# The last expert group in quarters, and the last norm split over TensorE, ScalarE and VectorE

### What is the reference?

```python
def hierarchical_moe(h, ...):
    ...
    for gi in range(N_GROUPS):
        hid = (jax.nn.silu(jnp.einsum("td,edf->tef", t, expert_w_gate[gi]))
               * jnp.einsum("td,edf->tef", t, expert_w_up[gi]))
        hid = hid * combine[:, gi, :, None].astype(hid.dtype)
        y = y + jnp.einsum("tef,efd->td", hid, expert_w_down[gi])
    return y.reshape(b, l, d)

def second_block(...):
    ...
        ffn = hierarchical_moe(h, ...)
        h = layer_norm_2(DEEPNORM_ALPHA * h + ffn, ln2_g[i], ln2_b[i])
    return h[:, N_META:]
```

### Which lines change?

For the last group only, the hidden rows are multiplied, turned and copied back in two halves of 128 columns. The down products run in quarters of 256 columns, each into a PSUM bank of its own, and ScalarE copies all four quarters. TensorE takes down 0, down 1, scatter 0, scatter 1, down 2, down 3, scatter 2, scatter 3.

In the last norm VectorE keeps token tile 0. For token tile 1 it multiplies the sums by the gain, TensorE brings the result to PSUM with the identity, adds by a product over two rows (minus the mean and the standard deviation against the rows of gain and shift, which a new transfer brings to SBUF), and ScalarE scales by the reciprocal deviation. The stores alternate between the tiles.

```diff
@@ -1411,6 +1411,11 @@
         LATE = NP - 5
         GAINS_AT = (3, 4, 5, 6)
         last_row = [arena(n, 512) for n in (0, 512, 1312, 5408)]
+        mean_dev = arena(1296, 2)
+        dev_rows = sm2[0:2, 0:P]
+        QUARTER_BANK = (0, 1, 3, 2)
+        AFTER_LN5 = ln_count(5, 1)
+        SPARE_UNIT = GATE[GROUPS_E[-2][1]]
         extra_slot = [arena(6944 + CH * n, CH) for n in range(WHOLE - RING)]
         combB = arena(1824, 2, NT)
         eg_s = rowB[:, 0, 0, :].rearrange("p (a b) -> p a b", a=2)
@@ -1475,6 +1480,26 @@
                 pe_dense(pe, mm)
                 for q in range(4):
                     last_gains(q)
+            pe.wait_ge(S.ln_v, AFTER_LN5 + 1)
+            pe.wait_ge(S.gains_v, 4)
+            mm(b_(0), C("ident"), X[:, 1, 0:512], start=True, stop=False)
+            keep_warm(2, 1)
+            pe.wait_ge(S.ln_v, AFTER_LN5 + 4)
+            pe.wait_ge(S.ln_s, AFTER_LN5 + 1)
+            nc.tensor.transpose(psum[0:2, 3, 0:P], mean_dev, C("ident")).then_inc(S.gains, 1)
+            pe.wait_ge(S.ln_v, AFTER_LN5 + 5)
+            mm(b_(1), C("ident"), X[:, 1, 512:1024], start=True, stop=False)
+            pe.wait_ge(S.ln_s, AFTER_LN5 + 3)
+            pe.wait_ge(S.in_meta, 32)
+            for half in range(2):
+                mm(b_(half), dev_rows, gain_and_shift()[:, half * 512:(half + 1) * 512], start=False, stop=True)\
+                    .then_inc(S.gains, 1)
+
+        def gain_and_shift():
+
+            words, a, b = parts(SPARE_UNIT)[0]
+            assert b - a >= 2
+            return words[0:2, 0:DM]
 
         def pe_gathered(pe, mm, keep_warm, last_gains):
 
@@ -1557,6 +1582,13 @@
                                                C("ident"))
                 last.then_inc(S.cT, 1)
 
+            def last_turn():
+
+                pe.wait_ge(S.cTv, NP - 1)
+                for f in range(2):
+                    pe.wait_ge(S.eu, NP + f)
+                    nc.tensor.transpose(psum[:, 3 - f, 0:P], hp[:, f * P:(f + 1) * P], C("ident")).then_inc(S.cT, 1)
+
             def scatter(p):
                 pe.wait_ge(S.sel, p + 1)
                 pe.wait_ge(S.yv, 2 * (p + 1))
@@ -1566,30 +1598,41 @@
                                   yg[:, half * 512:(half + 1) * 512], start=(p == 0), stop=False)
                 last.then_inc(S.sct, 1)
 
-            def last_scatter(half):
-                p = NP - 1
-                pe.wait_ge(S.sel, p + 1)
-                if half == 0:
-                    pe.wait_ge(S.xgv, 2 * NP + 1)
-                else:
-                    pe.wait_ge(S.yv, 2 * NP - 1)
+            def last_scatter(q):
+                half, cols = q // 2, slice((q % 2) * 256, (q % 2) * 256 + 256)
+                pe.wait_ge(S.sel, NP)
+                pe.wait_ge(S.yv, 2 * (NP - 1) + q + 1)
                 for t in range(T):
-                    mm(b_(4 + 2 * t + half), scat[p % 2][:, t * P:(t + 1) * P],
-                       yg[:, half * 512:(half + 1) * 512], start=False, stop=True).then_inc(S.sct, 1)
-
-            def down(p, halves=(0, 1)):
+                    last = mm(b_(4 + 2 * t + half)[:, cols], scat[(NP - 1) % 2][:, t * P:(t + 1) * P],
+                              yg[:, q * 256:(q + 1) * 256], start=False, stop=bool(q % 2))
+                    if q % 2:
+                        last.then_inc(S.sct, 1)
+
+            def last_down(q):
+
+                group = GROUPS_E[NP - 1]
+                w = P // len(group)
+                half, lo = q // 2, (q % 2) * 256
+                if q % 2 == 0:
+                    landed_wait(pe, DOWN[group[q]])
+                for f in range(2):
+                    pe.wait_ge(S.cTv, NP + f)
+                    for i, e in enumerate(group):
+                        c = f * P + i * w
+                        last = mm(psum[i * w:(i + 1) * w, QUARTER_BANK[q], 0:256], turned[(NP - 1) % 2][:, c:c + w],
+                                  block_of(DOWN[e], 4 * (e % 2) + 2 * half + f)[:, lo:lo + 256],
+                                  start=(f == 0), stop=(f == 1))
+                last.then_inc(S.d_mm, 1)
+
+            def down(p):
 
                 group = GROUPS_E[p]
                 w = P // len(group)
-                if p < NP - 1:
-                    for e in group[::2]:
-                        landed_wait(pe, DOWN[e])
+                for e in group[::2]:
+                    landed_wait(pe, DOWN[e])
                 pe.wait_ge(S.cTv, p + 1)
-                if p < NP - 1:
-                    pe.wait_ge(S.xgv, 2 * (p + 2))
-                for half in halves:
-                    if p == NP - 1:
-                        landed_wait(pe, DOWN[group[2 * half]])
+                pe.wait_ge(S.xgv, 2 * (p + 2))
+                for half in range(2):
                     for f in range(2):
                         for i, e in enumerate(group):
                             c = f * P + i * w
@@ -1606,14 +1647,17 @@
                     full_table()
                 if p < NP - 1:
                     gather(p + 1)
+                if p == NP - 1:
+                    last_turn()
+                    for half in range(2):
+                        for q in (2 * half, 2 * half + 1):
+                            last_down(q)
+                        for q in (2 * half, 2 * half + 1):
+                            last_scatter(q)
+                    continue
                 turn(p)
                 if 0 < p <= LATE:
                     scatter(p - 1)
-                if p == NP - 1:
-                    for half in range(2):
-                        down(p, (half,))
-                        last_scatter(half)
-                    continue
                 down(p)
                 if LATE <= p < NP - 1:
                     add_x(p - LATE)
@@ -1691,8 +1735,17 @@
                 act_gathered(act)
             with act.Else():
                 act_dense(act)
-            ln_sqrt(6, 0)
-            ln_sqrt(6, 1)
+            act.wait_ge(S.ln_v, AFTER_LN5 + 2)
+            nc.scalar.activation(mean_dev[:, 1:2], mv[:, 1, 1:2], ACT.Sqrt, bias=epsc).then_inc(S.ln_s, 1)
+            act.wait_ge(S.ln_v, AFTER_LN5 + 3)
+            nc.scalar.activation(sd[:, 0:1], mv[:, 0, 1:2], ACT.Sqrt, bias=epsc).then_inc(S.ln_s, 1)
+            act.wait_ge(S.gains, 5)
+            nc.scalar.copy(dev_rows, psum[0:2, 3, 0:P]).then_inc(S.ln_s, 1)
+            act.wait_ge(S.ln_v, AFTER_LN5 + 6)
+            for half in range(2):
+                act.wait_ge(S.gains, 6 + half)
+                nc.scalar.activation(X[:, 1, half * 512:(half + 1) * 512], b_(half), ACT.Identity, scale=rstd[:, 1:2])\
+                    .then_inc(S.gains_v, 1)
 
         def gains_out(act, q):
             act.wait_ge(S.gains, q + 1)
@@ -1716,15 +1769,18 @@
                 nc.scalar.activation(pg, psum[:, 2, 0:256], ACT.Silu).then_inc(S.eg, 1)
                 if p < NP - 1:
                     gathered(p + 1)
-                if p < NP - 1:
-                    act.wait_ge(S.used, DOWN[GROUPS_E[p][-1]] + 1)
-                else:
-                    act.wait_ge(S.d_mm, 3)
+                g = 11 + PLACE_OF[p]
+                if p == NP - 1:
+                    free_yg(act, p)
+                    for q in range(4):
+                        act.wait_ge(S.d_mm, 3 + q)
+                        nc.scalar.activation(yg[:, q * 256:(q + 1) * 256], b_(QUARTER_BANK[q])[:, 0:256], ACT.Identity,
+                                             scale=table[:, g:g + 1]).then_inc(S.yv, 1)
+                    continue
+                act.wait_ge(S.used, DOWN[GROUPS_E[p][-1]] + 1)
                 free_yg(act, p)
                 act.wait_ge(S.idx, 4)
-                g = 11 + PLACE_OF[p]
-                nc.scalar.activation(yg[:, 0:512], b_(0), ACT.Identity, scale=table[:, g:g + 1])\
-                    .then_inc(S.yv if p < NP - 1 else S.xgv, 1)
+                nc.scalar.activation(yg[:, 0:512], b_(0), ACT.Identity, scale=table[:, g:g + 1]).then_inc(S.yv, 1)
                 if p in GAINS_AT:
                     gains_out(act, GAINS_AT.index(p))
 
@@ -1851,31 +1907,36 @@
                 dve.wait_ge(S.sct, NP + 2 * half + t)
                 return v.bn_stats(stat[:, t, half, :], b_(4 + 2 * t + half))
 
-            def mean_and_gain(t):
-                link(half_stats(t, 1))
-                v.bn_aggr(mv[:, t, :], stat[:, t, :, :].rearrange("p n s -> p (n s)")).then_inc(S.ln_v, 1)
-                dve.wait_ge(S.ln_v, ln_count(6, t))
-                dve.wait_ge(S.gains_v, 4)
-                for half in range(2):
-                    f = slice(half * 512, (half + 1) * 512)
-                    last = v.scalar_tensor_tensor(X[:, t, f], b_(4 + 2 * t + half), mv[:, t, 0:1], last_row[half],
-                                                  ALU.subtract, ALU.mult)
-                link(last)
-
-            def scale_and_shift(t):
-                dve.wait_ge(S.ln_s, ln_count(6, t))
-                link(v.reciprocal(rstd[:, t:t + 1], sd[:, t:t + 1]))
```

(71 more changed lines are left out.)

### What did one profiled run look like?

One profiled execution on the slowest core, in us unless ns is written; L12 is line 12 of the kernel. 1 busy time (PEld: TensorE's weight loads), 2 busy tenths in 40 slices (PEclk: granted clock), 3 DMA queues, 4 the chain that ended last, 5 costly groups with the idle time before them and its releaser, 6 DMA issues.

```text
span 878.6 us, 12623 instructions
## 1 busy us (share of the span) xinstructions
PE 828.7 (94%) x5191; PEld 542.0 (62%) x5191; DVE 422.7 (48%) x965; ACT 186.0 (21%) x365; POOL 74.3 (8%) x69
## 2 busy tenths in 40 slices
PE   6999999999999999999999999999998996988883
PEld 3445867877677774588868888877455333333331
DVE  5734756866766778565094532643264120111004
ACT  3216703111101110331324224431021010010001
POOL 0025241600000000400000000000030000000000
PEclk9999999999999999999999999999999997998998
DMA  9998595833334556024343223222898999999992
GB/s 365 428 415 340 207 413 193 336 131 142 142 164 192 201 198 272 0 97 142 146 141 147 97 97 127 74 97 96 364 393 273 425 420 422 424 419 427 419 412 108
DMA packets 23790, 217.56 MB, mean 248 GB/s; under 512 B 2984, under 2 KB 3264, under 8 KB 9138
## 3 DMA queue, kind: packets, MB, share of 16 engines
q1 hardware_dynamic: 21330, 205.76, 59.1%
q0 software_dynamic: 2400, 10.95, 3.3%
HBM read 215.52 MB, written 2.10 MB: 248 GB/s over the span
## 4 chain that ended last, share of the span: by engine, by line
PE 77%; DMA 9%; SPq 6%; DVE 4%; issue 2%; ACT 1%; DVEq 0%; ACTq 0%
PE psum L2605 11%; PE psum L2581 10%; PE psum L543 8%; PE psum L495 7%; PE psum L2350 6%; DMA cst<-in_gates 5%; PE psum L1541 5%; SPq L2179 5%; PE psum L826 3%; PE psum L2543 3%; PE psum L2316 3%; DMA ring<-in_gates 2%; PE psum L620 2%; PE psum L2568 2%; PE psum L2335 1%
## 5 line engine op out<-in xcount | busy, mean ns | idle before, releaser
L1541 PE MATMUL psum<-ring,hT 128*32 128x512 f32 (+1 forms) x192 | 62.3, 639 | 16.8 <-issue 10.0
L543 PE MATMUL psum<-hT,ring 128*128 128x272 f32 x320 | 74.2, 393 | 0.0
L543 PEld LDWEIGHTS psum<-hT,ring 128*128 128x128 f32 x320 | 60.6, 190 | 12.9 <-issue 0.5
L1541 PE MATMUL psum<-scr,hT 128*32 128x512 f32 (+1 forms) x224 | 65.9, 646 | 0.5 <-DVE hT L1944 0.5
L2605 PE MATMUL psum<-scr 128*128 128x512 f32 x128 | 61.5, 592 | 0.0
L1977 DVE TENSOR_TENSOR scr<-psum,scr 128x256 f32<-128x256 f32 x9 | 3.8, 424 | 114.4 <-ACT scr L1716 114.4
L495 PE MATMUL psum<-hT,ring 128*128 128x256 f32 x256 | 58.6, 383 | 0.0
L2350 PE MATMUL psum<-ring,hT 128*128 128x512 f32 (+1 forms) x128 | 55.6, 599 | 2.3 <-ACT hT L2694 2.3
L495 PEld LDWEIGHTS psum<-hT,ring 128*128 128x128 f32 x256 | 47.5, 190 | 7.0 <-issue 0.6
L2605 PE MATMUL psum<-ring,scr 128*128 128x512 f32 x96 | 46.4, 593 | 0.0
L2350 PEld LDWEIGHTS psum<-ring,hT 128*128 128x128 f32 x128 | 25.5, 200 | 32.0 <-issue 32.0
(11 more groups left out here) (620 smaller groups left out, 1454.2 us busy)
## 6 DMA issues: line engine op xcount, KB each, us to landing
ring<-in_stream SPq DMA_DIRECT2D x54, 2048.0 KB, 9.4
ring<-in_downs SPq DMA_DIRECT2D x16, 1024.0 KB, 20.4
scr<-in_gates SPq DMA_DIRECT2D x8, 2048.0 KB, 29.0
ring<-in_gates SPq DMA_DIRECT2D x6, 2048.0 KB, 27.0
scr<-in_stream SPq DMA_DIRECT2D x4, 2048.0 KB, 16.5
scr<-in_gates SPq DMA_DIRECT2D x7, 1024.0 KB, 18.3
scr<-in_downs SPq DMA_DIRECT2D x6, 1024.0 KB, 23.1
rowB<-in_rows POOLq DMA_DIRECT2D x5, 1024.0 KB, 12.2
```

What stands on the lines that cost most here:

```text
L543: last = mm(psum[:, g % 4, 0:L2], w[:, k, m * P:(m + 1) * P], hT[:, k, :], start=(k == 0), stop=(k == KD - 1))
L1541: last = mm(psum[i * w:(i + 1) * w, 2, :], xg[p % 2][:, k, i * w:(i + 1) * w], block_of(GATE[e], k), start=(k == 0), stop=(k == KD - 1))
```

### How fast was the old version?

| | before |
|---|---|
| time, median of 3 runs | 875.86 us (873.23 to 876.07) |
| the profiled execution: its time | 880.37 us |
| the profiled execution: its span | 878.6 us |
| TensorE (PE) busy | 828.7 us, 94% |
| VectorE (DVE) busy | 422.7 us, 48% |
| ScalarE (ACT) busy | 186.0 us, 21% |
| chain that ended last | PE 77%, DMA 9%, SPq 6%, DVE 4%, ACT 1% |
| granted TensorE clock, mean | 0.983 of full speed |

### What was predicted before the run?

Behind the last expert products a chain passing from engine to engine was taken as the bound, not any one engine's load. Savings of 2.1 + 0.4 + 1.4 - 0.2 = 3.7 us gave 872.2 us, range 870.0 to 874.5.

### Faster or slower?

New time over old: 1.0019, so close to no change.

| | before | after |
|---|---|---|
| time, median of 19 runs each | 875.81 us (873.23 to 877.42) | 877.36 us (875.68 to 879.18) |
| ratio, after to before | | 1.0019 [1.0011, 1.0027] |
| the profiled execution: its time | 880.37 us | 876.18 us |
| the profiled execution: its span | 878.6 us | 874.4 us |
| TensorE busy | 828.7 us | 830.4 us |

The change makes the kernel slower by 0.19%, some 1.6 us. The two spans say the opposite, and must not be compared as they stand: the profiled execution of before took 4.6 us more than its median, and that lies ahead of the change. The last gate weights landed at 853.36 there and at 846.83 in the execution after. From that landing on, nothing but the changed code follows, so it is the point to measure from: 878.6 - 853.36 = 25.2 us before, 874.4 - 846.83 = 27.6 us after.

The account below looks back on a forecast made before the run.

Parts of the forecast that it names:

- run beside: Last norm: TensorE's four products for tile 1 (under 1.0 us each) overlap VectorE's work and end about then too.
- The prediction's strongest way to a slower kernel: Tail: unhidden weight loads double the down quarters (3.5 us more), a clock fall costs 2: 877.7 us; slower had 0.06.
- The quarters: Last group's down products: ScalarE's copy of 256 columns runs under the other quarter's product, taking 2.1 us off TensorE's waiting.
- Turning in halves: Last group, ahead of the down products: starts the product perhaps 0.4 us earlier than after the 0.44 us copy.
- The norm's own 1.4 us: Behind the last scatter: VectorE needs 5.7 us where before 7.1 passed, a saving of 1.4.
- charged the stores: Program's end: stores take 2.9 us behind the last scaling as before, plus 0.2 for four coming nearly together.

### Why was the prediction wrong?

I forecast 872.2 us, 3.7 us faster; the change made the kernel some 1.6 us slower (877.36 against 875.81, ratio 1.0019 [1.0011, 1.0027]).

**The main cause: TensorE's new products stand behind the end of an if, and TensorE reaches them only after a gap of 2.31 us.** The step that failed is the one that said TensorE's products for token tile 1 "run beside" VectorE's work and end with it. TensorE finished the last scatter at 860.75 and started the first of these products at 863.06, 2.31 us later, though what it waits for had been done by 857.7. The gathered experts are the body of the if, the dense ones the body of the else, and between the two places TensorE jumps over the else. In the kernel before, nothing followed the if on TensorE, so the way behind it cost nothing. Three runs show that the place is the cause. With the same products moved to the end of both bodies the gap vanished, the last scaling came 5.8 us behind the last scatter instead of 9.6, and the time went from 1.0019 to 0.9997 of before (875.24 us). In the kernel before, a product that waits for nothing, put behind the if, started 1.84 us after the last scatter. And the new norm alone, behind the if, made the kernel 0.31% slower (878.13 us, [1.0017, 1.0045]).

The transfers point to what happens in the gap. The kernel after has one instruction transfer in the 3 us from 860.0, at 860.4 (a packet of 0.02 MB), and TensorE resumes 2.7 us behind it; in the four profiled kernels with the gap it is 2.5 to 2.7 us. The kernel with the products inside the bodies has none in the 3 us from 861.7; there two start at 865.4 and 865.7, when TensorE is at its last products. The kernel before has such a transfer too, at 868.05, half a microsecond ahead of its last scatter's end, with no product behind it to be held up. The instruction queue's row in the kernel after, 860 to 863 us (packets, MB, share of 16 engines):

```profile
q8 instruction: 1, 0.02, 2.0%
```

The Trainium skill, "Runtime: NRT & Kernel Launch", section "Instruction fetch mechanics", says that a taken branch whose target is outside the window of fetched instructions has to wait for a transfer that fetches them. The trace agrees: one such transfer, and a gap of 1.84 to 2.36 us in the four profiled kernels that have work of TensorE behind the if. That the gap is this fetch is argued from these times; no run took the else away, or showed which engine a transfer serves.

**A second price came in some executions.** The prediction's strongest way to a slower kernel, 877.7 us, was made of two parts: TensorE's clock falling in the tail (2 us), and weight loads that don't hide behind products of 256 columns (3.5 us). In the profiled execution the clock did fall: the granted clock was 0.50 (1.2 of 2.4 GHz) from 864.0 to past 867.0, and two-pass products took 1.74 and 1.91 us instead of 1.02. In the three other profiled executions with a gap it stayed at 1.00, so that the gap brings the fall is not shown. With the new norm alone the gap was 2.15 us and the clock stayed at 1.00; from the last scatter to the last scaling that took 7.7 us against 9.6, which puts the clock's price at 1.9 us. Without the gap the same stretch takes 5.8, so the gap's price is 1.9 too. How often the clock falls in the timed runs isn't known: measured from the landing of the last gate weights the change would cost 2.3 us where it falls (27.6 against 25.2) and, as an estimate with the clock's 1.9 taken off, some 0.5 where it doesn't; the measured 1.6 lies between.

**The other part of that way did not happen.** Weight loads do hide behind passes of 256 columns: two quarters of the down products take 1.93 us, one half took 1.92. That its 877.7 us is so near the measured 877.36 is luck: most of it was a price that wasn't paid, and the gap wasn't in it.

**The quarters were forecast at 2.1 us and gave 1.1.** From the start of the down products to the last scatter's end before took 9.6 us, after takes 8.5 (852.24 to 860.75). The forecast counted four stretches of TensorE work of some 1.75 us, 7.0 in all, and put 2.2 of the 9.6 down to waiting (9.6 less 7.0 is 2.6). In the trace of before the stretches take 1.92 to 1.96 us and the waits for the two copies 0.90 and 0.99, 1.89 in all, so there was less to take off than the 2.1. And one wait stays in the quarters: I didn't ask what else the second half needs. Its weights land 10.0 us behind the last gate weights in the profiles with quarters, and TensorE waits 0.67 to 0.81 us for them (0.79 in the change: 1.89 - 0.79 = 1.1). The old order asked for them 10.35 us behind. Turning in halves was forecast at 0.4 and gave 0.2: from the landing to the down products 5.64 us became 5.41. Both parts alone took 874.71 us, ratio 0.9994 [0.9981, 1.0008]: not more than 1.7 us, and not shown to be a gain by the timed runs. They also make the old norm 0.4 us longer behind the last scatter (10.4 against 10.0), since token tile 0's sums are complete later in the scatter and its last statistics end 0.31 us behind the scatter instead of 0.13 ahead of it.

**The norm's own 1.4 us were right and worth almost nothing, since the stores set the end.** Without the gap the last scaling comes 1.3 us sooner behind the last scatter (5.8 against 7.15). But I charged the stores with 2.9 us behind the last scaling, plus 0.2. They are 1 MB in all, and where SyncE issues all four, the end comes 4.8 to 5.1 us behind the first store, whether the last scaling ends 2.2 us behind that store's issue (before) or 0.8 (the change):

| kernel | last scatter's end to first store's issue | first store's issue to the end |
|---|---|---|
| before | 868.58 to 873.57: 5.0 | 5.0 |
| quarters alone, old norm | 862.72 to 868.15: 5.4 | 5.0 |
| products in both bodies of the if | 862.41 to 867.47: 5.1 | 5.1 |
| new norm alone | 862.32 to 869.26: 6.9 | 4.8 |
| the change | 860.75 to 869.54: 8.8 | 4.9 |
| products in both bodies, tile 1's stores from ScalarE | 861.25 to 865.65: 4.4 | 6.4 |

Before, the scalings of the later pieces ran while the first were being stored. In the change three of the four pieces are there when the first store is issued, and the fourth comes 0.8 us later, since SyncE takes tile 1's first half first: tile 0's first half was scaled at about 865.1 (half of the 1.42 us from 864.37) and its store was issued at 869.96. Behind the last scaling the stores take 4.1 us, 1.2 more than before. With token tile 1's stores issued by ScalarE, which let tile 0's first store go at 865.65, the end was no sooner (10.85 us behind the last scatter instead of 10.2, 4.7 behind the last scaling, 6.4 behind the first store; the slowest store took 4.0 us to land, and why is open). So an early first store alone does not bring an early end. On SyncE's queue the new norm without the gap ends 10.2 us behind the last scatter where the old norm behind the same quarters ends 10.4: 0.2 us gained, of the 1.2 that I had counted for norm and stores together. On one queue, a store order that takes tile 0 first was not tried.

The sum, from the landing of the last gate weights in the profiled executions: turning -0.2, quarters -1.1, the split of the norm -1.3, the gap +1.9, the clock +1.9, the stores +1.2; together +2.4, against a measured 2.3 (27.57 less 25.24; the rest is rounding). The forecast had -0.4, -2.1, -1.4, nothing for gap and clock, and +0.2 for the stores.

### What carries over to other kernels?

Work that moves to another engine is placed in that engine's program, so look at what stands between it and the instruction before: behind an if with a long else, an engine that had nothing to do there pays for the way now. A trace of the old kernel shows no wait there; of the price it has at most the instruction transfer at the end of the body. Put the work into both bodies. For the end of a kernel with stores, ask when the first store can be issued and how long all of them take together, not only when the last piece is ready. Before comparing two spans, find the last common event ahead of the change, here a landing, and measure from there: the kernel before, and the same with one product more that nothing waits for, differed by 6.5 us ahead of it and by less than 0.1 behind it.

### What did the runs show of the hardware?

The way from the end of an if's body to the code behind the else kept TensorE idle for 1.84 to 2.36 us, in four kernels, each time with an instruction transfer that started 2.5 to 2.7 us ahead of the next product. The trace of the change named a VectorE instruction as what TensorE waited for (it had ended 0.24 us before), although the program has no such wait there; the releaser is inferred.

After an idle time of 2.31 us the granted clock fell to 0.50 in one execution, 0.9 us after TensorE had resumed; after 1.84, 2.15 and 2.36 us it stayed at 1.00 in three others.
